# Attention in an encoder layer: softmax sums inverted on VectorE between block transpositions, and every second low half on GpSimd

**Profiler page.** One profiled execution on the slowest core, in us unless ns is written; L12 is line 12 of the kernel. 1 busy time (PEld: TensorE's weight loads), 2 busy tenths in 40 slices (PEclk: granted clock), 3 DMA queues, 4 the chain that ended last, 5 costly groups with the idle time before them and its releaser, 6 DMA issues. The chain is left out here.

```text
span 2559.0 us, 35275 instructions
## 1 busy us (share of the span) xinstructions
PE 2318.7 (91%) x13621; PEld 2110.9 (82%) x13621; DVE 1531.6 (60%) x1766; ACT 1188.8 (46%) x1572; POOL 1089.9 (43%) x548
## 2 busy tenths in 40 slices
PE   5999999999999999999678888887869995999998
PEld 5999999999999999999656666766758884888887
DVE  6566776777667777775456555666668883113222
ACT  4335643454433563344256566656757773211121
POOL 2455555545445555554335555555600002534420
PEclk9999999999999999999889999999979997999999
DMA  3334344456434334444354334434144433743332
GB/s 125 117 129 140 124 157 167 165 185 227 166 119 142 126 128 160 160 159 155 103 117 105 93 93 101 93 78 92 31 153 158 156 99 138 271 165 112 126 133 82
DMA packets 244196, 342.33 MB, mean 134 GB/s; under 512 B 57711, under 2 KB 131279, under 8 KB 244030
## 3 DMA queue, kind: packets, MB, share of 16 engines
q1 hardware_dynamic: 184926, 245.16, 29.9%
q10 hardware_dynamic: 59104, 94.91, 12.2%
HBM read 232.68 MB, written 107.35 MB: 133 GB/s over the span
## 5 line engine op out<-in xcount | busy, mean ns | idle before, releaser
L601 POOL TENSOR_TENSOR a_w_lo<-a_raw,a_w_hi 128x1024 fp32r<-128x1024 f32 (+1 forms) x152 | 394.4, 2596 | 320.4 <-ACT a_w_hi L938 320.2
L1060 PE MATMUL a_acc<-a_w_hi,a_act_hi 128*128 128x256 f32 (+1 forms) x1512 | 435.0, 288 | 11.2 <-DVE a_stage L772 8.5
L1061 PE MATMUL a_acc<-a_w_lo,a_act_hi 128*128 128x256 f32 (+1 forms) x1512 | 430.5, 285 | 0.0
L1062 PE MATMUL a_acc<-a_w_hi,a_act_lo 128*128 128x256 f32 (+1 forms) x1512 | 430.4, 285 | 0.0
L1060 PE MATMUL a_acc<-a_act_hi,a_w_hi 128*128 128x384 f32 x1120 | 381.7, 341 | 16.4 <-DVE a_stage L772 12.1
L1062 PE MATMUL a_acc<-a_act_hi,a_w_lo 128*128 128x384 f32 x1120 | 375.8, 336 | 0.0
L1061 PE MATMUL a_acc<-a_act_lo,a_w_hi 128*128 128x384 f32 x1120 | 375.8, 336 | 0.0
L938 ACT ACTIVATE a_w_hi<-a_raw 128x1024 fp32r<-128x1024 f32 (+1 forms) x190 | 201.5, 1060 | 328.9 <-PE a_acc L1062 322.2
L1060 PEld LDWEIGHTS a_acc<-a_w_hi,a_act_hi 128*128 128x128 f32 x1512 | 292.1, 193 | 13.1 <-issue 9.6
L1061 PEld LDWEIGHTS a_acc<-a_w_lo,a_act_hi 128*128 128x128 f32 x1512 | 292.2, 193 | 0.0
L1062 PEld LDWEIGHTS a_acc<-a_w_hi,a_act_lo 128*128 128x128 f32 x1512 | 292.0, 193 | 0.0
(11 more groups left out here) (227 smaller groups left out, 5319.3 us busy)
## 6 DMA issues: line engine op xcount, KB each, us to landing
a_raw<-w_in SPq DMA_DIRECT2D x56, 1024.0 KB, 5.4
p_feat<-a_stage ACTq DMA_DIRECT2D x40, 768.0 KB, 4.7
stacks<-a_guest SPq DMA_DIRECT2D x72, 256.0 KB, 2.5
a_raw<-w_in SPq DMA_DIRECT2D x32, 512.0 KB, 4.6
p_tok<-a_stage ACTq DMA_DIRECT2D x20, 768.0 KB, 3.7
m_raw<-p_feat SPq DMA_DIRECT2D x24, 512.0 KB, 3.8
f_stage<-p_feat SPq DMA_DIRECT2D x12, 1024.0 KB, 6.0
a_guest<-p_tok SPq DMA_DIRECT2D x12, 768.0 KB, 5.2
```

The source lines that it names most:

```text
L601: nc.gpsimd.tensor_sub(slot_of(w_lo, r, b), weights_of(r, b), slot_of(w_hi, r, b).bitcast(F32))\
L1060: nc.tensor.matmul(out, s_hi, m_hi, start=begin, stop=False)
L1061: nc.tensor.matmul(out, s_hi, m_lo, start=False, stop=False)
L1062: last = nc.tensor.matmul(out, s_lo, m_hi, start=False, stop=end)
```

**Timings so far.**

| what | value |
|---|---|
| median of 3 runs | 2558.54 us (2555.6 to 2558.76) |
| the profiled execution | 2560.88 us, span 2559.0 us |
| busy over the span | PE 91%, DVE 60%, ACT 46%, POOL 43% |
| attention, 1400 to 1500 us: PE, DVE, ACT, POOL busy | 84.79, 60.06, 63.86, 54.72 us |
| granted TensorE clock in that stretch | 0.93 |
| 1170 to 1760 us: VectorE's reciprocal waits for the sums by DMA | 78.7 us in 24 waits, 9.1 us the longest |
| 1170 to 1760 us: GpSimd's normalising waits for the inverse by DMA | 114.9 us in 26 waits, 8.7 us the longest |

**Reference program.**

```python
def attend(qb):
    sc = jnp.einsum('bqkgd,bskd->bkgqs', qb, ka) * scale
    pr = jax.nn.softmax(sc, axis=-1)
    return jnp.einsum('bkgqs,bskd->bqkgd', pr, va)

att = jnp.moveaxis(lax.map(attend, qblocks), 0, 1).reshape(B, S, W_A)
y_a = (att * jax.nn.silu(z_a.astype(f32))).astype(x.dtype) @ w_ao
```

**Modification.** The trip of the sums through memory goes. VectorE transposes rows 64 to 127 of `num` in blocks of 32x32 (64x512), takes the reciprocal of one column of each block (64x16), and transposes that, broadcast to 64x512, into `spread`. GpSimd makes the low half of every odd pair (80 of 160 in place of 64). `spread` and `att` have four buffers in place of two, and `num` is free again once it is gated and its sums are transposed. The first six maxima use the banks of `scr` beside `top`, so that three unshifted scores may be under way at once.

```diff
--- before.py
+++ after.py
@@ -1601,7 +1601,7 @@
 HEADS_SLOT = 2
 NSLOT = HA // HEADS_SLOT
 CHUNKS = (2, 0, 1)
-RINGP, RINGW, NUMS = 4, 4, 3
+RINGP, RINGW, NUMS, ATTS, EARLY = 4, 4, 3, 4, 6
 BLOCK = 32
 
 
@@ -1628,7 +1628,7 @@
 NPAIR = len(attention_pairs())
 SLOT_PAIRS = NPAIR // NSLOT
 NCI = HA * NCH
-POOL_PAIRS = tuple(t for t in range(NPAIR) if t % 5 in (1, 3))
+POOL_PAIRS = tuple(t for t in range(NPAIR) if t % 2)
 LEAD, VALUE_AT = 8, 2.5
 
 
@@ -1654,18 +1654,9 @@
             done = t + VALUE_AT
             at("act", done + 0.6, "fold", ci)
             at("pool", done + 0.9, "gate", ci)
-            if ci < NCI - 1:
-                at("sp", done + 0.9, "send sums", ci)
-                at("sp", done + 1.7, "fetch sums", ci)
-                at("dve", done + 2.5, "invert", ci)
-                at("sp", done + 2.7, "send inverse", ci)
-                at("sp", done + 3.5, "fetch inverse", ci)
-                at("pool", done + 4.4, "normalise", ci)
-                at("sp", done + 5.0, "store", ci)
-            else:
-                at("dve", done + 0.9, "invert last", ci)
-                at("pool", done + 2.0, "normalise", ci)
-                at("sp", done + 5.6, "store", ci)
+            at("dve", done + 1.6, "invert", ci)
+            at("pool", done + 2.6, "normalise", ci)
+            at("sp", done + 3.4, "store", ci)
     for s in range(NSLOT):
         at("act", (s - 1) * SLOT_PAIRS + 1.5 if s else -2 * LEAD, "load q and k", s)
         at("act", (s - 1) * SLOT_PAIRS + VALUE_AT + 6.2 if s else -2 * LEAD, "load v and gate", s)
@@ -1674,7 +1665,7 @@
     return plan
 
 
-def attend(nc, p_feat, stacks, v_stacks, g_att, peaks, sums):
+def attend(nc, p_feat, stacks, v_stacks, g_att, peaks):
 
     with Scope(nc, "t") as sc:
         pairs = attention_pairs()
@@ -1691,9 +1682,9 @@
         p_hi = [sc.sb(f"p_hi{r}", [P, 2, CH], F32R) for r in range(RINGW)]
         p_lo = [sc.sb(f"p_lo{r}", [P, 2, CH], F32R) for r in range(RINGW)]
         num = [sc.sb(f"num{b}", [P, CH]) for b in range(NUMS)]
-        spread = [sc.sb(f"spread{b}", [DA, CH]) for b in range(2)]
-        att = [sc.sb(f"att{b}", [DA, CH]) for b in range(2)]
-        tot, inv = (sc.sb(n, [P, 2, CH // P]) for n in ("tot", "inv"))
+        spread = [sc.sb(f"spread{b}", [DA, CH]) for b in range(ATTS)]
+        att = [sc.sb(f"att{b}", [DA, CH]) for b in range(ATTS)]
+        turned, inv = sc.sb("turned", [DA, CH]), sc.sb("inv", [DA, CH // BLOCK])
         nmax, nmax_t = (sc.sb(n, [P, 2, BLOCK]) for n in ("nmax", "nmax_t"))
         top = sc.pb("top", [P, 2, CH])
         scr = [sc.pb(f"scr{b}", [P, 2, CH]) for b in range(2)]
@@ -1708,9 +1699,8 @@
         scored, exp_made, hi_made = sc.sem("scored"), sc.sem("exp_made"), sc.sem("hi_made")
         lo_dve, lo_pool = sc.sem("lo_dve"), sc.sem("lo_pool")
         valued, folded = sc.sem("valued"), sc.sem("folded")
-        sums_sent, sums_loaded = sc.sems("sums_sent", 2), sc.sems("sums_loaded", 2)
-        inv_made, inv_sent, inv_loaded = sc.sem("inv_made"), sc.sems("inv_sent", 2), sc.sems("inv_loaded", 2)
-        normed, gated, stored = sc.sem("normed"), sc.sem("gated"), sc.sems("stored", 2)
+        sums_turned, inv_made, inv_spread = (sc.sem(n) for n in ("sums_turned", "inv_made", "inv_spread"))
+        normed, gated, stored = sc.sem("normed"), sc.sem("gated"), sc.sems("stored", ATTS)
 
         last_pair = {ci: t for t, (_, _, ci, _, _, _) in enumerate(pairs)}
         chunk_of = {ci: (hd, c) for hd, c, ci, _, _, _ in pairs}
@@ -1732,6 +1722,13 @@
 
         def landed(n):
             return CREDIT + 16 * (n // 2 + 1)
+
+        def settled(n):
+            return CREDIT + 16 * (n // ATTS + 1)
+
+        def top_of(n):
+
+            return (top, scr[0], scr[1])[n % 3] if n < EARLY else top
 
         def slot_of_head(hd):
             return hd // HEADS_SLOT % 2
@@ -1754,26 +1751,12 @@
                         sp.dma_start(row.rearrange("o (j b c) -> o j b c", j=CH // P, c=BLOCK),
                                      peaks[n:n + 1].rearrange("n (b r) c -> n r b c", r=BLOCK)[:, 0:CH // P])\
                             .then_inc(max_loaded[n % 2], 16)
-                    elif kind == "send sums":
-                        sp.wait_ge(folded, CREDIT + n + 1)
-                        sp.dma_start(sums[0, n:n + 1, :], num[n % NUMS][DA:DA + 1, :]).then_inc(sums_sent[n % 2], 16)
-                    elif kind == "fetch sums":
-                        sp.wait_ge(sums_sent[n % 2], landed(n))
-                        sp.dma_start(tot[:, n % 2, :], sums[0, n].rearrange("(p j) -> p j", p=P)).then_inc(sums_loaded[n % 2], 16)
-                    elif kind == "send inverse":
-                        sp.wait_ge(inv_made, CREDIT + n + 1)
-                        sp.dma_start(sums[1, n].rearrange("(p j) -> p j", p=P), inv[:, n % 2, :]).then_inc(inv_sent[n % 2], 16)
-                    elif kind == "fetch inverse":
-                        sp.wait_ge(inv_sent[n % 2], landed(n))
-                        if n >= 2:
-                            sp.wait_ge(normed, CREDIT + n - 1)
-                        sp.dma_start(spread[n % 2][:], sums[1, n:n + 1, :].to_broadcast([DA, CH])).then_inc(inv_loaded[n % 2], 16)
                     elif kind == "store":
                         hd, c = chunk_of[n]
                         sp.wait_ge(normed, CREDIT + n + 1)
-                        sp.dma_start(g_att[hd * DA:(hd + 1) * DA, chunk_cut(c)], att[n % 2][:]).then_inc(stored[n % 2], 16)
-                for b in range(2):
-                    sp.wait_ge(stored[b], CREDIT + 16 * NCI // 2)
+                        sp.dma_start(g_att[hd * DA:(hd + 1) * DA, chunk_cut(c)], att[n % ATTS][:]).then_inc(stored[n % ATTS], 16)
+                for b in range(ATTS):
+                    sp.wait_ge(stored[b], CREDIT + 16 * NCI // ATTS)
 
             @block.gpsimd
             def _(pool):
@@ -1797,18 +1780,15 @@
                         pool.wait_ge(lo_pool, CREDIT + pool_steps_before("low", kind, n))
                         pool.wait_ge(folded, CREDIT + n + 1)
                         pool.wait_ge(v_loaded[slot_of_head(hd)], CREDIT + 48 * (hd // (2 * HEADS_SLOT) + 1))
-                        if n >= 2:
-                            pool.wait_ge(stored[n % 2], landed(n - 2))
-                        nc.gpsimd.tensor_mul(att[n % 2][:], num[n % NUMS][0:DA, :], gate[slot_of_head(hd)][:, hd % 2, chunk_cut(c)])\
-                            .then_inc(gated, 1)
+                        if n >= ATTS:
+                            pool.wait_ge(stored[n % ATTS], settled(n - ATTS))
+                        nc.gpsimd.tensor_mul(att[n % ATTS][:], num[n % NUMS][0:DA, :],
+                                             gate[slot_of_head(hd)][:, hd % 2, chunk_cut(c)]).then_inc(gated, 1)
                     elif kind == "normalise":
                         pool.wait_ge(lo_pool, CREDIT + pool_steps_before("low", kind, n))
                         pool.wait_ge(gated, CREDIT + pool_steps_before("gate", kind, n))
-                        if n == NCI - 1:
-                            pool.wait_ge(inv_made, CREDIT + NCI)
-                        else:
-                            pool.wait_ge(inv_loaded[n % 2], landed(n))
-                        nc.gpsimd.tensor_mul(att[n % 2][:], att[n % 2][:], spread[n % 2][:]).then_inc(normed, 1)
+                        pool.wait_ge(inv_spread, CREDIT + n + 1)
+                        nc.gpsimd.tensor_mul(att[n % ATTS][:], att[n % ATTS][:], spread[n % ATTS][:]).then_inc(normed, 1)
 
             @block.vector
             def _(dve):
@@ -1827,10 +1807,10 @@
                         if i == 0 and ci >= 2:
                             dve.wait_ge(max_turned, CREDIT + ci - 1)
                         if count == CH // P:
-                            nc.vector.tensor_reduce(out=nmax[:, ci % 2, i:i + 1], in_=top[:].rearrange("p a b -> p (a b)"),
+                            nc.vector.tensor_reduce(out=nmax[:, ci % 2, i:i + 1], in_=top_of(n)[:].rearrange("p a b -> p (a b)"),
                                                     axis=AX.X, op=ALU.max, negate=True).then_inc(max_made, 1)
                         else:
-                            nc.vector.tensor_reduce(out=nmax[:, ci % 2, 2 * i:2 * i + 2], in_=top[:], axis=AX.X,
+                            nc.vector.tensor_reduce(out=nmax[:, ci % 2, 2 * i:2 * i + 2], in_=top_of(n)[:], axis=AX.X,
                                                     op=ALU.max, negate=True).then_inc(max_made, 1)
                     elif kind == "turn maximum":
                         dve.wait_ge(max_made, CREDIT + last_pair[n] + 1)
@@ -1842,14 +1822,15 @@
                         nc.vector.tensor_sub(p_lo[n % RINGW][:], prob[n % RINGP][:], p_hi[n % RINGW][:].bitcast(F32))\
                             .then_inc(lo_dve, 1)
                     elif kind == "invert":
-                        dve.wait_ge(sums_loaded[n % 2], landed(n))
-                        if n >= 2:
```

(27 more changed lines are left out.)

**After the run.** Run time went down by 1.8%.

The changed kernel takes 2512.34 us (2507.26 to 2515.21) against 2558.34 us (2555.6 to 2558.76), four runs each: ratio 0.982, 95% interval 0.9802 to 0.9839, some 46 us faster. That is clear of the noise, but less than 2%. The forecast was 2474 us, faster by 84.

What follows compares the result with a forecast made beforehand. TensorE's own work was taken as the floor, 437 us for 160 pairs, with waits on top. Saving 83 us on pairs and some 4 us at the start, together about 85 us, gave 2474 us, likely 2440 to 2520.

Steps and rivals of the forecast that it cites:

- VectorE's reciprocal and GpSimd's normalising hold back the maxima and the low halves: In attention, both wait for a DMA mid-queue; TensorE waits 50.6 us for maxima and 31.9 us for low halves.
- The rest is a lower clock after such waits: On TensorE, time over the floor beyond those two waits: a lower clock afterwards, and stops when ScalarE issues its loads.
- 3.57 us a pair before: Attention's rate before the change, from 143 exponents over 510 us; about 570 us of stage, 134 us over the floor.
- VectorE has 25.6 us of work a head against 27.3, so it fits: VectorE's maxima, low halves, inversions and small steps per head stay under TensorE's 27.3 us floor, with little slack.
- 3.05 us a pair after: Attention's expected rate with the change: 160 pairs times 0.52 us saved, 83 us.
- The deeper start, where the first maxima run back to back, gives some 4 us: At the start of attention, maxima running back to back save some 4 us.
- The rival, a transposition of 3 us: On VectorE, inversion takes 6.5 us, a head 40 us, kernel ends near 2625 us; chance of slower 0.06.

**Why the prediction was right, and what it mis-sized.**

**The main cause.** The change is faster because two steps no longer wait in their engines' queues for the softmax sums' trip through memory: VectorE's reciprocal and GpSimd's normalising. Beside the loads of the next two heads' q, k and v the small transfers of the trip are late: the sums' 2 KB load, 1.8 us in the median, took up to 7.3 us, and part of the wait passed before it was issued. The reciprocal held VectorE's queue for 86.9 us in all; behind it stood the maxima, and behind those TensorE. In six of the eight slots (a slot is two heads, 20 pairs) this made, on average, one step of 11.4 us where an undisturbed pair takes 2.72. In the same slots the normalising held GpSimd's queue for 6.3 to 7.0 us until the inverse had come back, with a low half behind it that TensorE waited for; this made a second long step, of 6.7 us. The change brings the first to 4.4 us and the second to 2.72, some 42 and 24 us over the six slots, and pays part of it back elsewhere. With the loads of q, k, v and gate left out from the fifth head on, the kernel before falls from 2556 to 2465 us and the reciprocal's wait to 14.8 us, and the change then makes the kernel 10 us slower (2475 us). With the trip kept, but its waiting steps three to five pairs later in the queues and four buffers for them, the kernel takes 2513 us, the same as the changed one. How the gain divides between the two engines is read from the trace alone; no run moved one of them without the other.

**VectorE's reciprocal and GpSimd's normalising hold back the maxima and the low halves.** Right for both, by the two long steps. But the size of a wait did not tell its price: GpSimd's for the inverse looked the larger (114.9 against 78.7 us between 1170 and 1760 us) and cost the less, and with those loads left out it still stood at 104.0 us while nearly all pairs stepped at TensorE's 2.72 us. It cost time where a low half that TensorE needed next stood behind it.

**The rest is a lower clock after such waits.** Right. In the 6.8 us about the end of the third slot's longest wait (6.20 us of TensorE standing still for a maximum) the granted clock was 0.50, 1.2 GHz. From the first exponent to the last it was 0.94 before and 0.97 after, which is an estimated 18 us at most of the 45 us won there.

**3.57 us a pair before.** Too high. It was the rate of the first 143 pairs, carried on to all 160. The last two heads, beside which nothing loads, step 2.67 us a pair (50.65 us for 19 steps), and the mean was 3.468: 16 us of the forecast gain were never there. Read for every two heads by themselves, the rate would have shown that the loss comes with the loads.

**VectorE has 25.6 us of work a head against 27.3, so it fits; 3.05 us a pair after.** This is the step that cost most: measured 3.183, or 21 us over 160 pairs. The work was sized well (0.7 us forecast for a transposition, 0.707 and 0.704 measured; 1.66 us for the inversion, by its start and the next one's in the timeline, against 1.7), but a sum over a head does not see the order. With every odd low half on GpSimd, each inversion stands between the same two maxima as one of VectorE's low halves, 4.04 us from maximum to maximum where a pair has 2.72, and one such pair takes 3.3 to 3.4 us. The inversion one pair later gives 2492 us, and brings the step to 3.085 us: 16 of the 21 us. The old split of the low halves in the changed kernel (two pairs in five for GpSimd), which leaves one chunk in three without that meeting, gives 2498 us. So the second part of the change, every odd low half on GpSimd, cost 14 us beside the first, and alone, in the kernel before, it did nothing (2555.6 against 2557.5 us).

**The deeper start, where the first maxima run back to back, gives some 4 us.** No gain showed. From the first unshifted score to the first exponent were 24.8 us before (1267.04 to 1291.87) and 25.3 after (1268.50 to 1293.84): the early ones then waited 6.1 us for their q and k, and the first scores 5.4 us for the maxima's own trip through memory. In the other runs' profiles the same stretch took 24.6 to 26.1 us without the deeper start and 22.5 to 25.9 us with it.

**The rival, a transposition of 3 us.** Did not come.

Together: 16 us of starting rate, 21 us of the rate after, mostly queue order, and 4 us of start make up the 38 us by which the forecast was too fast, within a few us.

**What is left.** In the changed kernel, two heads beside loads still take 64.3 us against 58.3 without loads. The trace shows three parts: ScalarE issuing loads, TensorE waiting for GpSimd's low halves (16.4 us in eleven waits) and TensorE waiting for the maxima's transfer (14.7 us in five); which weighs most was not tried.

**What to carry to other kernels.**

Before a trip through memory is replaced, ask which queue stands still for it, and what stands behind that queue's wait: moving the waiting steps later, with buffers to allow it, was worth as much here as removing the trip. Don't rank the waits by their length: GpSimd's 114.9 us cost less than VectorE's 78.7, and what counts is what the slowest engine needs next from behind each of them. The Trainium skill, DMA: Bandwidth & Descriptors, section Rules for kernel authors, says to issue a transfer early and wait on its semaphore late; the run with the trip later agrees, 2513 against 2556 us. And when work moves onto an engine that paces a loop, don't sum over many rounds: write down what stands between two of its pacing steps, since one crowded round makes the loop late and the spare time of the next round doesn't give it back.

**What was not expected of the hardware.**

A 2 KB load that takes 1.8 us in the median took 7.3 us beside 0.4 to 0.8 MB loads issued from another queue. The Trainium skill, DMA: Bandwidth & Descriptors, section Queues, rings and completion order, says that each DMA engine goes round the queues it has work for, packet by packet; the delay of small transfers on one queue by loads on the other is in keeping with that, though no run here shows the order of the packets.

A transposition of 64x512 costs the same whether its source is written out (707 ns) or one column broadcast over 32 (704 ns). And the reciprocal is slow by the column: 64x512 took 3347 ns in the run with the trip later, where the last chunk is inverted at once, and 246 ns for 64x16, so two transpositions and the small reciprocal (1.66 us) are half the price of the direct way.
